# Recurrent stage of a hybrid RWKV-7 and sparse-attention step: chunks of 64 tokens in place of 32

### What is the reference?

```python
def rwkv7_scan(r, decay, k, v, kk, kka, s0):
    def step(s, inp):
        r_t, w_t, k_t, v_t, kk_t, kka_t = inp
        s_kk = jnp.einsum('bhvk,bhk->bhv', s, kk_t)
        s = s * w_t[:, :, None, :] - s_kk[..., None] * kka_t[:, :, None, :] + v_t[..., None] * k_t[:, :, None, :]
        return s, jnp.einsum('bhvk,bhk->bhv', s, r_t)
    xs = tuple(jnp.swapaxes(t, 0, 1) for t in (r, decay, k, v, kk, kka))
    s_final, ys = lax.scan(step, s0, xs)
    return jnp.swapaxes(ys, 0, 1), s_final
```

### What does the change do?

Chunks have 64 tokens, two a round in place of four, and the products of a chunk use 64x64 tiles of the array. The diagonal 32x32 blocks of the triangular matrix are inverted by the same five squares as before; the block below the diagonal of the inverse is then made by two more groups of products (side, corner) with a copy each. The masks, the tiles and the order of the engines follow, and the first product of a chunk (begin_q) moves to the close of the chunk before. Some tiles share memory that had their own before (rk with mix, y_n with y_c, y_g with y_sq, gate with g_th, y_out with y_2), and the waits follow.

```diff
@@ -979,22 +979,24 @@
 def stage_rwkv(nc, t, k, z_t, y_t, weights):
 
 
-    C = 32
+    C, H = 64, 32
     NC = P // C
-    BLK = 2 * NC
+    BLK = 2 * NC * 2
+    GR = NC * 2
...
         y_sum, y_var = s.sb("y_sum", [P, 8]), s.sb("y_var", [P, 8])
-        y_c, y_sq, y_n, y_g = (s.sb(n, [P, 8, HD]) for n in ("y_c", "y_sq", "y_n", "y_g"))
-        y_2, g_th, gate, y_out = (s.sb(n, E) for n in ("y_2", "g_th", "gate", "y_out"))
+        y_c, y_sq = s.sb("y_c", [P, 8, HD]), s.sb("y_sq", [P, 8, HD])
+        y_n, y_g = y_c, y_sq
+        g_th, y_2 = s.sb("g_th", E), s.sb("y_2", E)
...
+        def fourth(x, h):
+            return slice(C * x + H * h, C * x + H * h + H)
+
+        def sub(h):
+            return slice(H * h, H * h + H)
+
...
+        def block_no(e, c, p2):
+            return 2 * NC * e + 2 * c + p2
+
...
             def first_product(m):
 
-                pool.wait_ge(masked, 2 * m + 2)
+                pool.wait_ge(masked, 4 * m + 4)
                 if m:
                     pool.wait_ge(acc_ok, 4 * m)
-                pool.tensor_tensor(ta[1][:, :, 1, :], lower(gram[m % 2]), eye[:, None, :].to_broadcast([P, BLK, C]), ALU.add).then_inc(acc1_ok, 1)
+                if there(m + 2):
+                    pool.wait_ge(pm_ok, 2 * m + 5)
+                else:
+                    pool.wait_ge(kbt_ok, 2 * m + 2)
+                for i, (x, h) in enumerate(FOURTHS):
+                    w = fourth(x, h)
+                    pool.tensor_tensor(ta[1][w, :, 1, :], lower(gram[m % 2])[w, :, sub(h)], eye[w, None, :].to_broadcast([H, BLK, H]), ALU.add)\
+                        .then_inc(acc1_ok, 1)
+                    pool.wait_ge(acc1_ok, 4 * m + i + 1)
...
+            def grams(m, c):
+                if c == 0:
+                    pe.wait_ge(kbz_ok, m + 1)
+                    pe.wait_ge(a_ok, m + 1)
+                    pe.wait_ge(r_ok, m + 1)
+                    pe.wait_ge(clamped, min(m + 2, NT))
+                    if m:
+                        pe.wait_ge(inv_ok, 2 * m)
+                else:
+                    pe.wait_ge(masked, 4 * m + 2)
+                for i in range(2):
+                    for p2, x, e in HEADS:
+                        p = 2 * p2 + x
+                        last = pe.matmul(zz[half_of(x), e, 256 * p2 + P * i:256 * p2 + P * i + P], kbz[half_of(e), i, p, tokens(c)],
+                                         ar[m % 3][half_of(e), p, c, :, :].rearrange("p a c -> p (a c)"), start=True, stop=True)
                 last.then_inc(grammed, 1)
 
             def square(m, r):
 
                 pe.wait_ge(p_ok, 5 * m + r + 1)
                 if r == 0:
-                    pe.wait_ge(masked, 2 * m + 2)
+                    pe.wait_ge(masked, 4 * m + 4)
                 elif r == 1:
-                    pe.wait_ge(acc1_ok, m + 1)
+                    pe.wait_ge(acc1_ok, 4 * m + 4)
                 else:
                     pe.wait_ge(acc_ok, 4 * m + r - 1)
                 low = lower(gram[m % 2])
                 for b in range(BLK):
-                    for p in range(4):
-                        w = rows(p)
+                    for x, h in FOURTHS:
+                        w = fourth(x, h)
+                        by = pw[r % 2][w, b, sub(h)] if r == 0 else pw[r % 2][w, b, 0:H]
                         if r == 0:
-                            src, at = low[w, b, :], slice(64 * b, 64 * b + C)
+                            src, at = low[w, b, sub(h)], slice(64 * b, 64 * b + H)
                         elif r < 4:
                             src, at = ta[r % 2][w, b, :, :].rearrange("p i c -> p (i c)"), slice(64 * b, 64 * b + 64)
                         else:
-                            src, at = ta[r % 2][w, b, 1, :], slice(64 * b + C, 64 * b + 64)
-                        last = pe.matmul(zz[w, 0, at], pw[r % 2][w, b, :], src, start=True, stop=True)
+                            src, at = ta[r % 2][w, b, 1, :], slice(64 * b + H, 64 * b + 64)
+                        last = pe.matmul(zz[w, 0, at], by, src, start=True, stop=True)
                 last.then_inc(sq_ok, 1)
+
+            def side(m):
+
+                pe.wait_ge(flipped, m + 1)
+                for b in range(BLK):
+                    for x in range(2):
+                        w = fourth(x, 0)
+                        last = pe.matmul(zz[fourth(x, 1), 0, 64 * b:64 * b + H], lower(gram[m % 2])[w, b, sub(1)], pw[1][w, b, :],
+                                         start=True, stop=True)
+                last.then_inc(side_ok, 1)
+
+            def corner(m):
+
+                pe.wait_ge(side_c, m + 1)
+                for b in range(BLK):
+                    for x in range(2):
+                        w = fourth(x, 1)
+                        last = pe.matmul(zz[fourth(x, 0), 0, 64 * b + H:64 * b + 64], ta[1][w, b, 0, :], inv[m % 2][w, b, sub(1)],
+                                         start=True, stop=True)
+                last.then_inc(corner_ok, 1)
+
+            def begin_q(n, c):
+
+                if c == 0:
+                    pe.wait_ge(v_ok, n + 1)
+                    pe.wait_ge(masked, 4 * n + 4)
+                for p2, e, x in ALONG:
+                    last = pe.matmul(qy[half_of(x), e, 64 * p2:64 * p2 + 64], gram[n % 2][half_of(x), block_no(e, c, p2), 0, 0, :],
+                                     v_tok[n % 3][half_of(x), 2 * c + p2, half_of(e)], start=(p2 == 0), stop=False, skip_group_check=True)
+                return last
 
...
                 if m:
                     pe.wait_ge(y_copied, m)
-                for e in range(2):
-                    for p in range(4):
-                        pe.matmul(qy[rows(p), e, 0:64], g[rows(p), e, c, 0, 0, :], v_tok[n % 3][rows(p), c, half_of(e)], start=True, stop=False,
-                                  skip_group_check=True)
+                else:
+                    begin_q(0, 0).then_inc(y_ok, 1)
+                    pe.wait_ge(y_ok, 1)
                 pe.wait_ge(st, m + 1)
-                for p, e in HEADS:
-                    last = pe.matmul(qy[rows(p), e, 0:64], ar[n % 3][half_of(e), p, c, 0, :], now[half_of(e), p % 2, p // 2, :],
+                now = state[m % 2]
+                for p2, x, e in HEADS:
+                    last = pe.matmul(qy[half_of(x), e, 64 * p2:64 * p2 + 64], ar[n % 3][half_of(e), 2 * p2 + x, c, 0, :], now[half_of(e), x, p2, :],
                                      start=False, stop=True, skip_group_check=True)
                 last.then_inc(q_ok, 1)
-                for p in (0, 1):
-                    for e in range(2):
-                        last = pe.matmul(oo[half_of(e), p % 2, 0:64], k_tok[n % 2][rows(p), c, half_of(e)], v_tok[n % 3][rows(p), c, half_of(e)],
-                                         start=True, stop=False, skip_group_check=True)
-                last.then_inc(o_half, 1)
+                if c == 0:
+                    pe.wait_ge(b_ok, n + 1)
+                for p2, x, e in HEADS:
+                    pe.matmul(oo[half_of(e), x, 64 * p2:64 * p2 + 64], k_tok[n % 2][half_of(x), 2 * c + p2, half_of(e)],
+                              v_tok[n % 3][half_of(x), 2 * c + p2, half_of(e)], start=(p2 == 0), stop=False, skip_group_check=True)
 
             def solve(n, c):
                 m = NC * n + c
-                pe.wait_ge(o_half, 3 * m + 1)
-                for p in (2, 3):
-                    for e in range(2):
-                        last = pe.matmul(oo[half_of(e), p % 2, 64:128], k_tok[n % 2][rows(p), c, half_of(e)], v_tok[n % 3][rows(p), c, half_of(e)],
-                                         start=False, stop=False, skip_group_check=True)
-                last.then_inc(o_half, 1)
                 pe.wait_ge(q_copied, m + 1)
                 if c == 0:
-                    pe.wait_ge(acc_ok, 4 * n + 4)
-                for e in range(2):
-                    for p in range(4):
-                        last = pe.matmul(qy[rows(p), e, 64:128], inv[n % 2][rows(p), NC * e + c, :], q_tok[m % 2][rows(p), e, :],
-                                         start=True, stop=True)
+                    pe.wait_ge(inv_ok, 2 * n + 2)
+                for p2, e, x in ALONG:
+                    last = pe.matmul(qy[half_of(x), e, P + 64 * p2:P + 64 * p2 + 64], inv[n % 2][half_of(x), block_no(e, c, p2), :],
+                                     q_tok[m % 2][half_of(x), e, p2, :], start=False, stop=True, skip_group_check=True)
                 last.then_inc(u_ok, 1)
+
+            def take_in(n, c):
+                m = NC * n + c
+                now, u = state[m % 2], u_tok[m % 2]
+                pe.wait_ge(u_copied, m + 1)
+                for p2, x, e in HEADS:
+                    last = pe.matmul(oo[half_of(e), x, 64 * p2:64 * p2 + 64], b_tok[n % 2][half_of(x), 2 * c + p2, half_of(e)],
+                                     u[half_of(x), e, p2, :], start=False, stop=True, skip_group_check=True)
+                last.then_inc(o_ok, 1)
+                for p2, x, e in HEADS:
```

(189 more changed lines are left out.)

183 lines of the change are left out of this document (77 added, 106 removed).

### Where does the old version spend its time?

How to read it: one execution, slowest core, us unless ns; L and a number is a source line. 1 busy time by engine, 2 the same in 40 slices (tenths; PEclk the granted TensorE clock), 3 DMA queues, 4 the chain that set the end, 5 groups by cost and what they waited for, 6 DMA issues and landing times. The chain is left out here.

```text
span 3554.5 us, 73586 instructions
## 1 busy us (share of the span) xinstructions
PE 3287.0 (92%) x29368; PEld 1981.7 (56%) x29368; DVE 2139.6 (60%) x4326; ACT 1100.1 (31%) x2345; POOL 525.2 (15%) x764
## 2 busy tenths in 40 slices
PE   8999999999999999699999658888886899999998
PEld 4544445555555555466666437667665555555553
DVE  2018889999999999377766544546553344432211
ACT  4136650000000000255555245555552111111211
POOL 3330000000000000211011333433432000000000
PEclk9999999999999999699999766666776999999999
DMA  5241111111111111332111641222212511121110
GB/s 157 74 106 50 42 46 56 56 56 56 55 61 55 56 56 50 88 80 53 42 37 29 213 122 41 51 48 52 53 28 68 167 63 57 62 75 63 48 39 24
DMA packets 215719, 233.95 MB, mean 66 GB/s; under 512 B 28665, under 2 KB 190900, under 8 KB 214884
## 3 DMA queue, kind: packets, MB, share of 16 engines
q1 hardware_dynamic: 147832, 110.00, 11.4%
q0 software_dynamic: 23696, 59.79, 5.9%
q10 hardware_dynamic: 43868, 59.62, 4.8%
HBM read 158.69 MB, written 70.63 MB: 65 GB/s over the span
## 5 line engine op out<-in xcount | busy, mean ns | idle before, releaser
L409 PE MATMUL fro_acc<-h_t,fro_w 128*128 128x416 f32 x3280 | 1175.0, 516 | 0.0
L409 PEld LDWEIGHTS fro_acc<-h_t,fro_w 128*128 128x128 f32 x3280 | 614.7, 190 | 542.9 <-issue 535.9
L692 DVE TENSOR_SCALAR_CACHE_REDUCE fro_work<-scores,fro_real 128x384 uint8<-128x384 f32 (+6 forms) x462 | 656.2, 1474 | 2.1
L516 ACT ACTIVATE fro_out<-fro_acc 128x416 f32<-128x416 f32 (+3 forms) x230 | 118.1, 513 | 794.0 <-PE fro_acc L409 711.2
L2134 PE MATMUL mrg_po<-mrg_wo,mrg_mrg 128*128 128x512 f32 (+1 forms) x544 | 238.2, 596 | 5.1 <-DVE mrg_mrg L2239 5.1
L3070 DVE CUSTOM_DVE_ANT_0 att_seen<-att_ps,scores 128x512 f32<-128x512 f32 (+3 forms) x320 | 181.4, 608 | 100.8 <-PE att_ps L2956 100.3
L2166 PE MATMUL mrg_pg<-mrg_wg,mrg_x_t 128*128 128x512 f32 (+1 forms) x544 | 236.3, 592 | 0.0
L658 DVE SCALAR_TENSOR_TENSOR scores<-fro_work,w_idx,scores 128x512 f32<-128x512 f32 (+3 forms) x280 | 188.0, 671 | 39.2 <-ACT fro_work L573 12.2
L2134 PEld LDWEIGHTS mrg_po<-mrg_wo,mrg_mrg 128*128 128x128 f32 (+1 forms) x544 | 101.1, 186 | 139.2 <-issue 133.8
L3040 ACT ACTIVATE att_seen<-att_seen,att_shift 128x128 f32<-128x128 f32 (+15 forms) x128 | 152.7, 1195 | 84.1 <-DVE att_shift L3078 84.1
L2956 PE MATMUL att_ps<-att_kt,att_qt 64*128 64x512 f32 (+3 forms) x640 | 159.7, 588 | 14.2 <-POOL att_sel L2927 14.2
(11 more groups left out here) (441 smaller groups left out, 4667.4 us busy)
## 6 DMA issues: line engine op xcount, KB each, us to landing
z_t<-fro_out ACTq DMA_DIRECT2D x180, 208.0 KB
fro_w<-in_w_in SPq DMA_DIRECT2D x41, 512.0 KB, 4.1
mrg_m_in<-z_t POOLq DMA_DIRECT2D x56, 256.0 KB, 3.5
scores<-in_cache_kv POOLq DMA_DIRECT2D x108, 128.0 KB, 3.2
rwk_zi<-z_t SPq DMA_DIRECT2D x80, 129.0 KB, 2.6
z_t<-fro_out ACTq DMA_DIRECT2D x45, 192.0 KB
scores<-in_x_prompt SPq DMA_DIRECT2D x16, 512.0 KB, 8.2
mrg_x<-in_x_prompt SPq DMA_DIRECT2D x16, 512.0 KB, 3.6
```

The costliest lines, as they stand in the source:

```text
L409: last = pe.matmul(acc[e % 2][:, 0:CW], w[block_no % 3][:, kk, :], h_t[:, kk, CW * g:CW * g + CW], start=(kk == 0), stop=(kk == KD - 1))
L692: chain.mark(dve.tensor_scalar(junk[b % 2][:, 0:n], scores[:, c:c + n], realf[:, b:b + 1], None, op, ALU.add, accum_out=count[:, b:b + 1]))
```

### What were the times without the change?

| | |
|---|---|
| time, median of 3 runs | 3555.86 us (3547.37 to 3557.55) |
| span of the profiled execution | 3554.5 us |
| TensorE busy | 3287.0 us (92%) |
| VectorE busy | 2139.6 us (60%) |
| ScalarE busy | 1100.1 us (31%) |
| GpSimd busy | 525.2 us (15%) |

### What happened to the run time?

New time over old: 0.9779, so faster.

| | before | after |
|---|---|---|
| time, median | 3553.09 us (4 runs) | 3475.78 us (4 runs, 3467.8 to 3477.89) |
| ratio | | 0.9779, 95% interval 0.976 to 0.9798 |
| span of the profiled execution | 3554.5 us | 3476.3 us |

What follows compares the result with a forecast made beforehand. The prediction took the tensor engine to bound the recurrent stage; about 9 us of relief, less joining and added chain waits, left 30.5 us a round, 80 us off over sixteen rounds: 3476 us, between 3415 and 3545.

Steps and rivals of the forecast that it cites:

- That TensorE sets the pace: Recurrent stage: the tensor engine is the limit, busy 43.1 of 50 us at a granted clock of 0.64.
- The relief of 9 us from the chunk products: Recurrent stage, each round: chunk products fall from 17.6 us to 8 to 9 us, about 9 us saved.
- at this clock: Pricing of recurrent-stage tensor work at the old kernel's granted clock, with squares kept at 1.93 us each.
- The 6 us added to the inverse's chain: Chain of the inverse, each round: masking, transposes, a sum in four pieces, side and corner with copies add some 6 us.
- the sum: Recurrent stage: following the new order by durations gives about 30.5 us a round, 5 us less; times 16, 80 us off.
- The strongest way to the other side: Inverse's chain, through GpSimd's first product and VectorE's centring, exceeds 36 us a round; time near 3580 us; slower given 0.11.

### Why the prediction came out right, and what it had wrong

The forecast was 3476 us and a round of 30.5 us; measured were 3475.78 us and 30.85. The direction and the size of the gain were right. How it is made up was not, and that the time was met to within a microsecond is luck.

**The main cause of the outcome.** TensorE's busy time a round in the recurrent stage fell from 30.9 to 24.4 us, 16 rounds of it, while its idle time rose from 5.0 to 6.4 us: 5 us a round, 80 us. In that idle time waits for other engines rose from 3.0 to 6.3 us, and pauses for which the trace shows no wait fell from 1.9 to 0.1. Two things lie behind the 6.5 us of busy time. Half as many chunk products are issued, 128 a round instead of 256, and their rows fell from 18.2 to 9.9 us. And the granted clock of TensorE rose from 0.68 to 0.83 of full speed, so that untouched work became faster as well: squares of 32x64 from a mean of 283 to 243 ns, transposes from 434 to 305 ns.

How much each gave can only be estimated. With filler products added that held the clock of the old kernel at 0.84, all its other TensorE work took 25.3 us a round, every old product included. While that work ran the clock was 0.86 on average, by the records of the trace; it was 0.65 in the old kernel and 0.80 in the new one, and in proportion the old work takes about 27 us at 0.80. By this estimate the clock gave somewhat more than half of the 6.5 us and the new products the rest: the joining and the dearer 64x64 products use up much of what the halved count saves. Executions of the old program agree: one with a mean clock of 0.926 over the whole program took 3539.2 us, one with 0.912 took 3570.95. Fewer products alone did not do it in the old order: with 96 of the 256 left out and nothing else changed, the clock fell from 0.70 to 0.54 and the time by 7.5 us, within noise. With the filler, which held the clock at 0.84 and 0.80, leaving out the same 96 took 46.9 us off. In the new order, 96 products more cost 46.5 us, with the clock at 0.90. A higher clock without added work was not run, so its share is not shown by an experiment of its own.

**That TensorE sets the pace.** Right in the main: it is busy for 86% of eight rounds in the old kernel and for 79% in the new one. But in the new one its waits have another owner: in eight rounds 50.6 of 51.6 us of idle time stand ahead of the squares and of side, the first joining group, behind the chain of the inverse. Leaving out 48 of the 128 new products a round changed nothing (3478 us); the clock fell to 0.76 and TensorE waited longer for that chain.

**The relief of 9 us from the chunk products.** The prediction put a round of old chunks at 17.6 us and of new ones at 8 to 9. The rows gave 18.2 and 9.9, a relief of 8.4 us, but the second at the higher clock. In the old kernel with filler, at 0.84, the old chunks' rows sum to 15.6 us, so at like clocks the relief is about 6, an estimate. The reason given, 64 products for a chunk instead of 56, was a miscount: it is 64 in both, and halving the chunks halves the products. The step that failed is the price "at this clock": the prediction took chunk products and squares (1.93 us each, a square at the lower level) at the clock of the kernel before and had no term for a clock that moves. It moved from 0.68 to 0.83.

**The 6 us added to the inverse's chain.** Of the relief of 9 us, 1 was to go to the joining products and, by the sum, about 3 to waits. Waits for other engines rose by 3.3 us a round, so this term was right, and so was its place, the chain of the inverse. The joining, products and copies and transpose, is worth 24 us in all by the run without it, 1.5 us a round, although TensorE waits 15.7 us in eight rounds ahead of side alone: without the joining it waited 23.1 us in eight rounds for GpSimd's first product, where it was 12.3 with it.

So the sum was 8 less 3, and the trace has 6.5 less 3.3, with 1.9 more from pauses that went away and that the sum did not have. The relief was too large, came in good part from the clock, and the shortfall was made good by the pauses; that is the luck in the number.

**The strongest way to the other side**, a chain longer than 36 us, did not come: the round is 30.85 us. GpSimd's first product takes 3.96 us in four steps, as feared, where it took 0.72 in one, and TensorE waits for it 12.3 us in eight rounds, 1.5 us a round.

**A part not priced.** The first products of a chunk now run ahead of the wait for the copy of y, on which TensorE had stood idle 16.9 us in eight rounds. Put into the old kernel alone this took 16 us off (ratio 0.9959, 0.9939 to 0.9979). It did not remove the wait: TensorE still waited 13.9 us in eight rounds for that copy, and its idle time did not fall. Its busy time did, from 30.9 to 28.3 us a round in the profiled execution, with the clock at 0.74 instead of 0.68.

**What stays open.** What sets the clock. Adding 64x64 products raised it (0.83 to 0.90) and thinning them lowered it (to 0.76), yet not to the 0.70 of the old order; leaving out the small joining products raised it (to 0.87), and so did the moved first products in the old kernel. Tile size and order both remain, with shares unknown. Why the pauses went away is open too, and the number of handoffs between engines was not changed alone in any run.

### What carries over to other kernels?

In a stage where the granted clock lies between its two levels, price TensorE work at both, and read the clock of the same stretch after every change: work taken away can lower the clock and come back as slower products everywhere. A chain through several engines that was hidden behind TensorE's queue can become the next limit when the queue gets short; TensorE's idle rows, by what ended them, show whether that has happened. Moving products that need nothing ahead of a wait was a gain by itself here; whether it shortened the wait or raised the clock has to be read from the idle time and the clock.

### What did the runs show of the hardware?

The granted clock of TensorE (its two levels are 1.2 and 2.4 GHz) did not simply fall when work was added or rise when it was taken away. In the same stretch of the stage it was 0.70 in the old kernel, 0.54 with 96 small products a round fewer, 0.84 with 12 full-array products a round more and 0.75 with the first products of a chunk moved; it was 0.83 in the new kernel, 0.76 with 48 products a round fewer, 0.90 with 96 more and 0.87 without the joining. TensorE paused for up to 2.0 us within a group of products with no wait in the trace, 15.3 us in eight rounds of the old kernel and 0.5 in those of the new. The same 64 records of a square took 1.93 us at the lower level and 1.07 to 1.09 at the higher. A filler product of 128x128 by 256 columns shows as two records of 379 to 796 ns each, and the line was busy for 0.7 us a product, against the 0.21 to 0.43 us that were put down for one.
